# Start-up loads, the evictions of the cached logits, and half-tile expert up weights in a hybrid decoder step

## The diff under test

Three edits. The constants are loaded in two parts (the unit matrix first), the query weights come right behind the first x tile, and TensorE and VectorE take turns between turning x tiles and projecting; GpSimd's writes of empty list rows come behind its first key loads. The cached logits are evicted by ScalarE in place of VectorE. Each expert's up weights are two transfers of 1 MB with a semaphore each; the first half of a slot is released after half of the up products of a pass.

```diff
@@ -166,7 +166,7 @@

     jobs = []
     add = lambda key, who: jobs.append((key, who))
-    for t in range(NT):
+    def xT(t):
         add(("xT", t, 0), "act")
         add(("xT", t, 1), "dve")

@@ -178,8 +178,17 @@
         for i in range(3):
             add(("rt", t, i), "act")

-    qkv(0)
-    for t in range(1, NT):
+    xT(0)
+    add(("q", 0), "dve")
+    xT(1)
+    add(("q", 1), "dve")
+    xT(2)
+    add(("kv", 0), "dve")
+    xT(3)
+    add(("kv", 1), "dve")
+    xT(4)
+    rt(0)
+    for t in range(2, NT):
         qkv(t)
         rt(t - 1)
         if t >= 2:
@@ -197,7 +206,7 @@
             kT(b + 1)
         for c in range(5):
             add(("sd", b, c), "act")
-            add(("sl", b, c), "dve")
+            add(("sl", b, c), "act")
         if b % 4 == 3:
             for c in range(5):
                 add(("sc", b // 4, c), "dve")
@@ -526,6 +535,7 @@

         bank_filled = {"act": sem("banks_filled_for_scalar"), "dve": sem("banks_filled_for_vector")}
         bank_read = {"act": sem("banks_read_by_scalar"), "dve": sem("banks_read_by_vector")}
+        ident_in = sem("identity_in")
         consts_in = sem("consts_in")
         rotary_in = sem("rotary_in")
         x_in = [sem(f"x_in{t}") for t in range(NT)]
@@ -580,11 +590,12 @@
         kept_listed_in = sem("kept_lists_in")
         spread_ready = sem("list_rows_repeated")
         index_ready = sem("row_numbers_ready")
-        w13_in = [sem(f"expert_up_weights_in{s}") for s in range(5)]
+        w13_in = [[sem(f"expert_up_weights_in{s}_half{half}") for s in range(5)] for half in range(2)]
         w2_in = [sem(f"expert_down_weights_in{s}") for s in range(5)]
         gathered = [sem(f"gathered{s}") for s in range(3)]
         turned = sem("gathered_turned")
         up = sem("up_done")
+        up_half = sem("expert_up_first_half_done")
         sig_ready = sem("sigmoid_ready")
         silu_done = sem("silu_done")
         act_ready = sem("act_ready")
@@ -718,10 +729,8 @@

         @block.sync
         def _(sp):
-            sp.dma_start(cst, a["consts"]).then_inc(consts_in, 16)
-            for t in range(4):
-                sp.dma_start(xs[:, t, :], xp[:, t, :]).then_inc(x_in[t], 16)
-            sp.dma_start(xs[0:NS, 4, :], xsm).then_inc(x_in[4], 16)
+            sp.dma_start(cst[:, 0:P], a["consts"][:, 0:P]).then_inc(ident_in, 16)
+            sp.dma_start(xs[:, 0, :], xp[:, 0, :]).then_inc(x_in[0], 16)

             def load_ring(name):
                 n = ring_no[name]
@@ -730,7 +739,11 @@
                 sp.dma_start(ring_view(name), RING_ITEMS[n][1]).then_inc(ring_in[n % 2], 16)

             load_ring("wq")
+            for t in range(1, 4):
+                sp.dma_start(xs[:, t, :], xp[:, t, :]).then_inc(x_in[t], 16)
+            sp.dma_start(xs[0:NS, 4, :], xsm).then_inc(x_in[4], 16)
             load_ring("wkv")
+            sp.dma_start(cst[:, P:], a["consts"][:, P:]).then_inc(consts_in, 16)

             sp.wait_ge(pages_in, 16)
             for b in range(DB):
@@ -762,16 +775,20 @@
             sp.wait_ge(pv_done, 4 + 4)
             load_ring("wo0")

-            def up_weights(e, s):
-                return w13[s], a["w_exp13"][0][e:e + 1].rearrange("a (p k) n -> p (a k) n", p=P)
+            def up_weights(e, s, half):
+                ks = slice(4 * half, 4 * half + 4)
+                return w13[s][:, ks, :], a["w_exp13"][0][e:e + 1].rearrange("a (p k) n -> p (a k) n", p=P)[:, ks, :]

             def down_weights(e, s):
                 return w2[s], a["w_exp2"][0][e:e + 1].rearrange("a (p k) n -> p (a k) n", p=P)

             def load_up(e, s, passes):
                 if passes:
+                    sp.wait_ge(up_half, passes)
+                sp.dma_start(*up_weights(e, s, 0)).then_inc(w13_in[0][s], 16)
+                if passes:
                     sp.wait_ge(up, passes)
-                sp.dma_start(*up_weights(e, s)).then_inc(w13_in[s], 16)
+                sp.dma_start(*up_weights(e, s, 1)).then_inc(w13_in[1][s], 16)

             def load_down(e, s, passes):
                 if passes:
@@ -884,8 +901,6 @@
             ins.then_inc(rows_cleared, 1)
             link(nc.gpsimd.memset(empty[:, :, :], BIG))
             link(nc.gpsimd.memset(empty[:, :, 2], 0.0))
-            for i in range(4):
-                pool.dma_start(lists.rearrange("(i p n) k -> i p n k", i=4, p=P)[i], empty).then_inc(emptied, 16)

             def some_keys(b):
                 load_keys(pool, b, keys_by_pool, 0, POOL_PAGES)
@@ -893,6 +908,8 @@
             pool.wait_ge(pages_in, 16)
             some_keys(0)
             some_keys(1)
+            for i in range(4):
+                pool.dma_start(lists.rearrange("(i p n) k -> i p n k", i=4, p=P)[i], empty).then_inc(emptied, 16)

             for t in range(NT):
                 if t in (2, 4):
@@ -1106,11 +1123,13 @@
                     keysT(b + 1)
                 if b == 4:
                     filled(act, ("sc", 0, 4))
-                q, o1 = 32 * (b % 4), 64 * (1 - b % 2)
+                q, o1, o2 = 32 * (b % 4), 64 * (1 - b % 2), 64 * (b % 2)
                 for c in range(5):
                     bk = take(act, ("sd", b, c))
                     w = 512 if c < 4 else DT
                     frees(nc.scalar.activation(relS[q:q + 32, 512 * c:512 * c + w], bk[o1:o1 + 32, 0:w], ACT.Relu, scale=c_idx), ("sd", b, c))
+                    bk = take(act, ("sl", b, c))
+                    frees(copy(logit[o2:o2 + 64, b // 2, 512 * c:512 * c + w], bk[o2:o2 + 64, 0:w], scale=HD ** -0.5), ("sl", b, c))
                 if 1 <= b <= PG:

                     g = b - 1
@@ -1324,11 +1343,12 @@
                     ins = nc.tensor.transpose(b[0:cols, P * j:P * j + rows], src, ident[0:rows, 0:rows])
                 fills(ins, key)

-            pe.wait_ge(consts_in, 16)
-            for t in range(NT):
+            def turn_x_tile(t):
                 pe.wait_ge(x_in[t], 16)
                 for i in range(2):
                     turn4(("xT", t, i), [xs[0:ROWS[t], t, P * k:P * k + P] for k in range(4 * i, 4 * i + 4)], ROWS[t])
+
+            pe.wait_ge(ident_in, 16)

             def in_halves(b, lhs, w, width, ks):

@@ -1348,13 +1368,21 @@
                     ins = mm(b[0:ROWS[t], 0:width], xT[:, k, span(t)], w[:, k, 0:width], start=(k == 0), stop=(k == KT - 1))
                 fills(ins, key)

-            def qkv(t):
+            def queries(t):
                 read(pe, ("xT", t, 0))
                 read(pe, ("xT", t, 1))
+                project(("q", t), t, weights(pe, "wq"), 512)
+
+            def keys_values(t):
+                project(("kv", t), t, weights(pe, "wkv"), KVW)
+
+            def qkv(t):
                 if t < 4:
-                    project(("q", t), t, weights(pe, "wq"), 512)
-                    project(("kv", t), t, weights(pe, "wkv"), KVW)
+                    queries(t)
+                    keys_values(t)
                     return
+                read(pe, ("xT", t, 0))
+                read(pe, ("xT", t, 1))
                 w, w2_ = weights(pe, "wq"), weights(pe, "wkv")
                 b, b2_ = claim(pe, ("q", t)), claim(pe, ("kv", t))
                 for k in range(KT):
@@ -1370,7 +1398,17 @@
                 turn4(("rt", t, 1), [rowsR[0:n, s, j, :] for j in range(4, 8)], n)
                 turn4(("rt", t, 2), [rowsR[0:n, s, 8, :]], n)

-            qkv(0)
+            turn_x_tile(0)
+            queries(0)
+            turn_x_tile(1)
+            queries(1)
+            turn_x_tile(2)
+            keys_values(0)
+            turn_x_tile(3)
+            keys_values(1)
+            turn_x_tile(4)
+            rt(0)
+
             def dots(t):
                 for h in range(IH):
                     if h == 0:
@@ -1378,12 +1416,12 @@
                     b = claim(pe, ("dot", t, h))
                     fills(mm(b[:, 0:KEYS[t]], qT[0:IDX, h, span(t)], kk_prompt[0:IDX, 0:KEYS[t]], start=True, stop=True), ("dot", t, h))

-            for t in range(1, NT):
+            for t in range(2, NT):
                 qkv(t)
                 rt(t - 1)
-                if t >= 2:
-                    dots(t - 1)
+                dots(t - 1)
             rt(NT - 1)
+            pe.wait_ge(consts_in, 16)

             sel = const("sel", NS).rearrange("p (g q) -> p g q", g=2)
             b = claim(pe, ("wsel",))
@@ -1687,11 +1725,14 @@
                 return [slot] * 3 + [kept]

             def up_x(e):
-                slots = weights_of(e, w13_in)
+                slots = weights_of(e, w13_in[0])
                 pe.wait_ge(turned, e + 1)
                 if e >= 2:
                     pe.wait_ge(act_ready, e - 1)
                 for kk in range(KT):
+                    if kk == KT // 2:
+                        ins.then_inc(up_half, 1)
+                        weights_of(e, w13_in[1])
                     for g in range(4):
                         q = slice(32 * g, 32 * g + 32)
```

(53 more changed lines are left out.)

## The program it belongs to

```python
q, k, v, qi, ki, wi, u, ga, gb = split(x @ w_in)          # rope on q, k, qi, ki
# samples: keys are 2048 cached rows, read by pages, and 8 new ones
dots  = einsum('bthd,bsd->bths', qi, ki_all) * IDX_DIM ** -0.5
score = einsum('bth,bths->bts', wi, relu(dots))
idx   = top_k(score, 256)                                 # 128 for the prompt
p     = softmax(q @ k_sel * HEAD_DIM ** -0.5);  o = p @ v_sel
mix   = (sigmoid(ga) * (o @ w_att_out) + sigmoid(gb) * (pool_mix(u) @ w_pool_out)) @ w_out
h     = layer_norm(alpha * x + mix)
y     = swiglu(h, w_sh13, w_sh2)                          # shared expert
for e in range(64):                                       # 8 chosen per row
    y += combine[:, e] * swiglu(h, w_exp13[e], w_exp2[e]) # 1024 -> 2 x 256 -> 1024
out   = layer_norm(alpha * h + y), then a gated per-layer embedding is added
```

## Baseline

| | |
|---|---|
| profiled execution | 1347.09 us |
| its span | 1345.4 us |
| mean granted TensorE clock | 0.963 |
| TensorE busy | 1235.0 us, 92% |
| VectorE busy | 634.0 us, 47% |
| ScalarE busy | 243.5 us, 18% |
| GpSimd busy | 457.1 us, 34% |
| DMA moved | 318.65 MB, mean 237 GB/s |
| expert up products (L1697) | 355.6 us busy, 32.2 us waited for expert weights |
| chain of waits | TensorE 56%, DMA 30%, VectorE 7% |

### Profiler output for the unedited kernel

One profiled execution on the slowest core, in us unless ns is written; L12 is line 12 of the kernel. 1 busy time (PEld: TensorE's weight loads), 2 busy tenths in 40 slices (PEclk: granted clock), 3 DMA queues, 4 the chain that ended last, 5 costly groups with the idle time before them and its releaser, 6 DMA issues.

```text
span 1345.4 us, 20753 instructions
## 1 busy us (share of the span) xinstructions
PE 1235.0 (92%) x7495; PEld 516.8 (38%) x7495; DVE 634.0 (47%) x1099; ACT 243.5 (18%) x506; POOL 457.1 (34%) x574
## 2 busy tenths in 40 slices
PE   6999888999999898999799999898999988988997
PEld 3446443445545554544232223232322322222443
DVE  1335679969992443574323332333233332231875
ACT  1025241032255310111011101110110110101211
POOL 5435424412144100165444434244443433421010
PEclk9998989999989899999899999999999998989999
DMA  8224220122111248114799999999999999988961
GB/s 281 58 80 133 65 92 9 63 73 74 38 25 29 78 139 347 42 42 158 286 398 413 415 413 410 405 405 417 396 412 398 404 404 390 398 361 304 414 158 47
DMA packets 98106, 318.65 MB, mean 237 GB/s; under 512 B 51641, under 2 KB 53437, under 8 KB 80024
## 3 DMA queue, kind: packets, MB, share of 16 engines
q1 hardware_dynamic: 74432, 267.85, 51.6%
q0 software_dynamic: 22960, 47.45, 10.1%
q10 hardware_dynamic: 624, 2.12, 0.5%
HBM read 298.70 MB, written 31.33 MB: 245 GB/s over the span
## 4 chain that ended last, share of the span: by engine, by line
PE 56%; DMA 30%; DVE 7%; issue 2%; ACT 2%; POOL 2%; SPq 1%; POOLq 0%; DVEq 0%; ACTq 0%
DMA arena<-in_w_exp 24%; PE ps L1348 13%; PE ps L1697 11%; PE ps L1710 5%; PE ps L1627 4%; PE ps L1324 3%; DMA arena<-y_rows 3%; PE ps L1437 3%; PE ps L1487 2%; PE ps L1534 2%; DMA arena<-h_rows,arena 2%; PE ps L1467 1%; PE ps L1618 1%; PE ps L1337 1%; DMA arena<-in_w_in 1%
## 5 line engine op out<-in xcount | busy, mean ns | idle before, releaser
L1697 PE MATMUL ps<-arena 128*32 128x512 f32 x3072 | 355.6, 617 | 36.4 <-DMA arena<-in_w_exp 32.2
L2193 DVE STREAM_TRANSPOSE arena<-arena 128x1024 f32<-128x1024 f32 x48 | 99.8, 2080 | 254.3 <-DMA arena<-h_rows,arena 254.3
L1006 POOL DMA_INDIRECT arena<-h_rows,arena x192 | 193.0, 1005 | 67.9 <-issue 67.3
L1697 PEld LDWEIGHTS ps<-arena 128*32 128x32 f32 x3072 | 97.7, 113 | 263.4 <-issue 218.9
L1710 PE MATMUL ps<-arena 128*32 128x512 f32 x1536 | 173.6, 592 | 0.8 <-DVE arena L2214 0.8
L1348 PE MATMUL ps<-arena 128*128 128x512 f32 (+1 forms) x384 | 169.4, 600 | 4.4 <-DMA arena<-in_w_in 4.4
L1065 ACT ACTIVATE arena<-ps 128x512 f32<-128x512 f32 (+5 forms) x226 | 102.7, 486 | 373.2 <-PE ps L1324 206.3
L1013 POOL DMA_INDIRECT y_rows<-arena x48 | 48.7, 1015 | 304.0 <-DVE arena L2214 292.7
L1348 PEld LDWEIGHTS ps<-arena 128*128 128x128 f32 x384 | 73.7, 195 | 92.5 <-issue 91.8
L1710 PEld LDWEIGHTS ps<-arena 128*32 128x32 f32 x1536 | 49.8, 110 | 115.3 <-issue 115.3
L1279 ACT ACTIVATE arena<-ps 128x256 f32<-128x256 f32 x48 | 18.4, 383 | 381.3 <-PE ps L1697 381.3
(11 more groups left out here) (234 smaller groups left out, 1309.9 us busy)
## 6 DMA issues: line engine op xcount, KB each, us to landing
arena<-in_w_exp SPq DMA_DIRECT2D x64, 2048.0 KB, 23.2
arena<-in_w_exp SPq DMA_DIRECT2D x64, 1024.0 KB, 17.7
arena<-in_w_in SPq DMA_DIRECT2D x6, 2048.0 KB, 7.9
arena<-y_rows SPq DMA_DIRECT2D x5, 2048.0 KB, 12.7
arena<-y_rows SPq DMA_DIRECT2D x5, 1024.0 KB, 7.9
arena<-in_x_prompt SPq DMA_DIRECT2D x8, 512.0 KB, 6.5
arena<-in_cache_v SPq DMA_DIRECT2D x128, 32.0 KB, 1.7
arena<-in_w_out SPq DMA_DIRECT2D x2, 2048.0 KB, 8.1
```

The source lines that it names most:

```text
L1006: pool.indirect_dma_start(out=xg[s][:, 256 * g:256 * g + 256], out_offset=None, in_=h_quarters, in_offset=bass.IndirectOffsetOnAxis(ap=fro ...
L1697: ins = mm(ps[e % 2][q, :], xgT[e % 2][:, kk, q], w13[slots[g]][:, kk, :], start=(kk == 0), stop=(kk == KT - 1))
L2193: v.transpose(xgT[e % 2].rearrange("p c (g i) -> p g c i", g=4), xg[e % 3].rearrange("p (g j c) -> p g c j", g=4, c=KT)).then_inc(turned, 1)
```

## On the chip

Faster: a run takes 1.5% less time than it did.

| | before | after |
|---|---|---|
| median | 1343.53 us (4 runs, 1342.95 to 1348.38) | 1321.85 us (4 runs, 1321.22 to 1323.99) |
| ratio | | 0.9854, 95% interval 0.9833 to 0.9875 |
| span of the profiled execution | 1345.4 us | 1320.6 us |
| mean granted clock | 0.963 | 0.967 |
| TensorE busy | 1235.0 us | 1224.9 us |

What follows compares the result with a forecast made beforehand. Three stages, three limits: TensorE waiting for VectorE's evictions in the cached part, input weights at the start, full DMA engines in the expert stage. Sum: 1343.7 - 8 - 2 - 2 = 1332 us, range 1320 to 1344 us.

Steps and rivals of the forecast that it cites:

- The cached part: 8 us forecast: Cached part: of 13.8 us of TensorE waits for VectorE's logit evictions, 5 to 6 return as ScalarE waits; about 8 us saved.
- ScalarE is indeed full at the end: Cached part, last three samples: no pooling product follows, so ScalarE, with five more evictions per sample (2.5 to 3 us), becomes the limit.
- The saving reaches the end: Behind the cached part: TensorE and VectorE are nearly full and simply start earlier, so its saving of about 8 us reaches the end.
- The start: 2 us forecast: Start: first projection near 12 us instead of 22.3 us, less about 8 us of turning x tiles; some 2 us saved.
- The expert stage: 2 us forecast: Expert stage: same bytes, so earlier release only lengthens the DMA queue; about 2 us gained once.
- full DMA engines: Expert stage: DMA engines 0.99 busy at 397 GB/s, while TensorE has 38 us idle in 550.
- the one-time gain of 2 us: Expert stage: a pass can begin on half of its weights, which gains about 2 us once.
- The way to a slower kernel through smaller transfers: Expert stage: 1 MB transfers move fewer bytes per second, 1% on 500 us; chance of over 0.5% slower overall 0.07.
- The forecast's slower side: Whole kernel: 1% on 500 us from smaller transfers plus 3 us from ScalarE holding up TensorE, 1351 us; over 0.5% slower 0.07.

## Afterwards

### Why the prediction was right, and where its sizes were off

**Main cause.** The kernel went from 1343.53 to 1321.85 us mainly because TensorE no longer waits for VectorE in the part on the cached keys. VectorE had to evict the logits and to do 96 top-k steps for the prompt, in one order; the steps (about 0.4 to 0.7 us each) stood ahead of evictions, PSUM banks stayed taken, and TensorE stood. With only these evictions moved to ScalarE the kernel took 1328.55 us against 1342.24 us, 13.7 us less, and the part, from the first index product to the last score product, fell from 105.5 to 94.1 us. With the evictions left on VectorE and the top-k steps left out, TensorE's waits for them went from 13.8 us to nothing and the part took 88.9 us: it is the steps between them, not VectorE's 683 ns for an eviction. The chain of waits of the kernel before, 186 to 212 us, says the same (L1914 and L1916 are the top-k steps, L1927 the evictions):

```profile
by line: DVE arena L1916 35.3%; DVE arena L1927 25.8%; DVE arena L1914 23.0%; PE ps L1416 9.8%; PE ps L1324 4.3%; issue 1.7%; PE ps L1419 1.6%
```

That VectorE and ScalarE take their instructions strictly in order is also what the Trainium skill states (PSUM — Partial Sum Buffer, Engine vs sequencer instructions). The traces agree: in the kernel before, the fourth logit product of the sixth sample was done at 186.7 us, and its eviction began at 191.8 us, behind top-k steps and the eviction ahead of it.

**The cached part: 8 us forecast, 11 to 14 us measured.** The prediction took 13.8 us of waits for VectorE and let ScalarE give 5 to 6 us of them back. The mechanism and the 13.8 us were right; the saving was put too low, for two reasons. The part before and after, up to the end of the last score product (stretch, length, busy time of TensorE, its weight loads, VectorE, ScalarE and GpSimd with their instructions, granted clock, DMA share, GB/s):

```profile
110.80:216.90 106.10, 91.60 (x409) 45.87 (x409) 74.33 (x191) 37.32 (x80) 37.20 (x74) 0.95 0.23 63
```

```profile
102.70:194.90 92.20, 87.43 (x409) 45.77 (x409) 52.67 (x153) 58.67 (x121) 37.19 (x74) 1.00 0.28 78
```

First, TensorE's idle time fell from 14.5 to 4.8 us, 9.7 us and not 8 (it was 5.6 us with only the evictions moved, and 3.8 us with everything but the split weights). Second, and larger, is a term that the sum put at nothing: the same 409 instructions were busy for 4.2 us less (2.5 and 3.1 us less in the other two). Some of this can be the clock, 0.95 before and 1.00 after. Some can be the stops themselves: logit products that follow one another start 0.43 us apart, while one behind a wait lasts 0.59 us, and with the top-k steps left out TensorE was busy for 85.1 us at a clock of 0.98. How the 4.2 us divide was not measured.

Nor is all of the new idle time ScalarE's. Its copies and relus account for 2.3 us of the 4.8 us (1.3 + 0.4 + 0.3 + 0.3; 4.7 us with only the evictions moved), "issue" for 0.8 us, and 1.6 us are a wait for the last sample's cached keys: GpSimd issued their last page at 174.2 us, and TensorE turned them from 179.4 us on. With the top-k steps left out, a gap of 4.4 us stands at the same place (GpSimd's last page issued at 177.8 us, TensorE on from 180.5 us). The keys are therefore probably the next limit of this part; no run tried it.

ScalarE is indeed full at the end, 9.61 of 10 us busy from 180 to 190 us, but TensorE does 9.67 us of work beside it:

```profile
180.00:190.00 10.00, 9.67 (x51) 4.68 (x49) 0.00 (x0) 9.61 (x20) 0.76 (x1) 1.00 0.08 27
```

I had judged ScalarE's load against a TensorE without waits. What it had to beat was VectorE's pace, some 10 us for each of the last samples (its evictions for three of them run from 184.2 to 215.7 us), and ScalarE needs 7.4 us for one (180.2 to 187.6 us in its timeline after the change).

**The saving reaches the end: right.** With ScalarE's evictions alone the part is 11.4 us shorter and the kernel 13.7 us faster; VectorE's long top-k of the samples starts at 197.1 us after the whole change and at 222.0 us before, and every mark behind it moves with it.

**The start: 2 us forecast, 3 to 5 us measured.** The prediction let the first projection start at 12 us in place of 22.3 us and took 8 us off for turning x tiles. With the new start alone the kernel gained 3.1 us (ratio 0.9983, 0.996 to 1.0006, which doesn't exclude zero), with the new order of the loads alone 4.6 us (0.997, 0.9951 to 0.9989). The projection started at 13.6 us and not at 12 us. Turning four x tiles was taken as 8 us; before it took 1.97 us a tile beside the transfers, but once the tiles are there 8 transposes take 1.04 us, so some 4 us. And the turn-taking was not needed for the gain. With the loads alone one tile is turned ahead of the query weights and the other four as they land behind them (14.8 to 20.1 us), and TensorE goes on into 64 projection products without a gap, in 26.1 us; in the kernel before, after 4.4 us of idle time, the same 64 took 29.0 us. With the turns TensorE stands for 6.1 us ahead of the first projection, needs 9.08 us for 16 products that take 7.11 us the next time, and waits 2.2 us for x tile 1, whose second half VectorE copies only behind the rotation of tile 0's queries. It starts 6.5 us sooner than with the loads alone and is all but level at the first index product (102.7 and 103.0 us).

**The expert stage: 2 us forecast, nothing measured.** With the split weights alone the kernel took 1342.34 us against 1342.24 us, and the whole change without the split 1321.12 us (ratio 0.9857, against 0.9854 with it). The reason given, full DMA engines, was right: 406 GB/s before, 404 GB/s with the split. What failed is the one-time gain of 2 us, for a pass that can begin on half of its weights: a size for which the prediction gave no row. The way to a slower kernel through smaller transfers did not come either. The Trainium skill (DMA: Bandwidth & Descriptors, Bandwidth) lists transfers of 1 MB at a lower rate than ones of 16 MB and has the rule to batch to 1 MiB or more. Here several transfers are in flight at a time (2 MB of weights landed 23.5 us after their issue, and at 406 GB/s they alone would take an estimated 5.2 us), and halving 2 MB to 1 MB cost no rate beyond the 406 and 404 GB/s. (The forecast's slower side, 1343.7 + 5 + 3, adds up to 1351.7 us and not to 1351 us; nothing hangs on it.)

**The range.** The terms were 8 + 2 + 2 = 12 us; the time fell by 21.7 us. 1321.85 us is in the range of 1320 to 1344 us, at its low edge. That is in part luck: the direction and the main mechanism were right, but nothing that the prediction named reached below 1332 us, and the gain was 1.8 times the forecast. What stays open: the parts alone multiply to 0.9905 x 0.9983 = 0.989 and the two together measured 0.9857 (0.9834 to 0.9879). The gap of some 4 us lies within the three intervals taken together, and with the ratio of the loads alone (0.997) the product is 0.9875; whether the parts also help each other was not settled. Nor was it tried how the list writes of GpSimd weigh in the start.

### What to carry to other kernels

An eviction frees a bank for the busiest engine, so it belongs on an engine that has nothing long ahead of it in its order: look at what stands between two evictions, and compare the pace of the new engine with the pace of the old one in that stretch, not with an ideal one. Early bytes helped most here where they let the busiest engine run on without a gap; starting it sooner and then letting it stand gave much of that back. Where the transfers of this kernel kept the DMA engines at 0.99, cutting them finer and issuing them sooner was worth nothing that could be measured.

### What the runs showed of the hardware

TensorE's first products after idle time ran at half rate while the column of the granted clock showed 1.00. The first stretch of the projection after the change, in the columns of busy time by stretch:

```profile
13.00:18.00 5.00, 4.37 (x6) 2.02 (x7) 0.00 (x0) 0.00 (x0) 4.12 (x8) 1.00 1.03 333
```

The projection products of tile 0 after the change, 13 to 23 us, and those of the kernel with the loads alone, 20 to 30 us, which followed transposes without a gap (duration min/median/max in ns):

```profile
L1368 PE MATMUL ps<-arena x16: 592/592/1192, 13.6 to 22.1; 128*128 128x512 f32 x16
```

```profile
L1351 PE MATMUL ps<-arena x24: 542/592/697, 20.1 to 29.7; 128*128 128x512 f32 x16, 128*128 128x452 f32 x8
```

1192 ns against 592 ns is the factor of 2 that lies between TensorE's two levels, 1.2 and 2.4 GHz. The Trainium skill (TensorE: Matmul & The Clock Gate, What's actually happening) calls the low level the default and says that activity releases it, and the durations agree. The clock column must be read together with the durations.

Elsewhere the column and the durations agree. From 190 to 200 us of the kernel before the clock was 0.66, and products of 0.59 us took 1.06 us there between 193.6 and 199 us; it was 1.00 in all stretches up to 220 us after the change. How busy TensorE was before does not tell the dips apart in these rows: the clock was 0.50 from 100 to 110 us of the kernel before, behind a stretch with 9.18 of 10 us busy, and 1.00 from 160 to 170 us, behind one with 6.31 of 10 us busy.

While VectorE set the pace of the cached part, such dips cost next to nothing: with the start alone, with the loads alone and with the split alone the granted clock over the part was 0.95, 0.92 and 0.95, and the part took 106.2, 105.0 and 106.0 us.
